# Normalising x inside its transposition: a rearranged opening of a one-core decoder layer

## The diff under test

It keeps x as loaded. For every tile VectorE scales the identity by the column of inverse roots, which gives a 128 by 128 diagonal (`row_scale`), and TensorE multiplies each 128 by 128 block of x by that diagonal in an ordinary float32 product in place of a transposition. Tiles 3, 5 and 7 are squared on VectorE, the others on ScalarE. The ada_w columns of blocks 0 and 1 come in two transfers with rows of 256 columns in place of four with rows of 128, and the third projection weight (AB) is loaded behind the first pair of ada_w blocks. The AX weight is split ahead of the first modulation, AB's after the second. Blocks 0 and 1 are split half by half, and the projection products wait for each half by itself. The `keep_clock` calls in the opening are 8 and 10 products, where they were 24 and 8; a later call of 10 goes.

```diff
@@ -144,14 +144,14 @@
         ADA_SINGLES = 2
         ADA_GROUPS = ADA_SINGLES + (KT - ADA_SINGLES) // 2
-        ada_first = sb("ada_first", o_q, [ADA_SINGLES, KT, 2 * P])
+        ada_first = sb("ada_first", o_q, [KT, 2, ADA_SINGLES * P])
         ada_pairs = [sb(f"ada_pairs{n}", o, [KT, 2, 2 * P]) for n, o in enumerate((o_k, o_v, o_q))]
         ba_split = sb("ba_split", o_w + 54 * KIB, [KT, 4 * NH], F32R)
         ba_raw = sb("ba_raw", o_w + 48 * KIB, [KT, P])
         ba_rows = sb("ba_rows", o_w + 52 * KIB, [L])
         x_lo4 = sb("x_lo4", o_z, [4, D])
         x_hi4 = sb("x_hi4", o_a, [4, D])
-        squares = sb("squares", o_w + 36 * KIB, [2, D])
+        h_early = sb("h_early", o_h, [TT, 2, KT, P])
         HF_SLOTS = 4
         hf = sb("hf", o_w + 36 * KIB, [HF_SLOTS, BANK])
@@ -480,6 +481,12 @@
             half = u // KT
             return store[:, half * TH:(half + 1) * TH, part, u % KT, :]
+        def squares(tt):
+            return h_early[:, tt, 0, :, :].rearrange("p k n -> p (k n)")
+
+        def row_scale(tt):
+            return h_early[:, tt, 1, KT - 1, :]
+
         def turn(k, half):
             return 2 * k + half
@@ -776,12 +783,11 @@
                 sp.dma_start(w_raw[:, W_SLOT[pos], :, :], win_v[:, :, W_BASE[pos]:W_BASE[pos] + P]
                              ).then_inc(raw_in(W_SLOT[pos]), 16)
-            def load_ada_first(k):
+            def load_ada_first():
                 for part in range(2):
-                    sp.dma_start(ada_first[:, k, :, part * P:(part + 1) * P],
-                                 ada_v[:, :, part * D + k * P:part * D + (k + 1) * P]
-                                 ).then_inc(s.ada_first_in[k], 16)
+                    sp.dma_start(ada_first[:, :, part, :], ada_v[:, :, part * D:part * D + ADA_SINGLES * P]
+                                 ).then_inc(s.ada_first_in[0], 16)
             def load_ada_pair(k):
@@ -794,12 +800,11 @@
             for n in range(TT // 2):
                 load_x(n)
-            load_ada_first(0)
+            load_ada_first()
             load_first(AX)
-            load_ada_first(1)
             load_first(AC)
+            load_ada_pair(2)
             load_first(AB)
-            load_ada_pair(2)
             load_ada_pair(4)
             load_ada_pair(6)
             sp.dma_start(ba_raw[:, :, :], win_v[:, :, 3 * AW + 4 * DNW + 2 * NH - P:3 * AW + 4 * DNW + 2 * NH]
@@ -1414,17 +1419,21 @@
                 act.activation(rstd[:, 2 * pair:2 * pair + 2], var[:, 2 * pair:2 * pair + 2],
                                ACT.Sqrt).then_inc(s.norm_rstd, 2)
-            for tt in range(TT):
+            def square(tt, tiles):
+
                 wait(x_in(tt), 16)
-                if tt >= 2:
-                    wait(s.norm_ss, N1 + tt - 1)
-                act.activation(squares[:, tt % 2, :], x_rows(tt), ACT.Square,
-                               accum_out=ss[:, tt:tt + 1]).then_inc(s.norm_ss, 1)
-                if tt == 1:
-                    root(0)
-                elif tt % 2 == 0 and tt > 2:
-                    root(tt // 2 - 1)
-            root(TT // 2 - 1)
+                act.activation(squares(tt), x_rows(tt), ACT.Square,
+                               accum_out=ss[:, tt:tt + 1]).then_inc(s.norm_ss, tiles)
+
+            square(0, 1)
+            square(1, 1)
+            square(2, 2)
+            root(0)
+            square(4, 2)
+            root(1)
+            square(6, 2)
+            root(2)
+            root(3)
             wait(s.cols_ready, 1)
             act.activation(c_act[:, :], col_a[:, C_C:C_C + KT], ACT.Silu).then_inc(s.c_act_ready, 1)
@@ -1438,6 +1447,11 @@
                                bias=scale1_base[:, k:k + 1]).then_inc(s.ada_mod, 1)
             def modulate(k):
+
+                def high(half):
+
+                    wait(s.norm_hf, turn(k, half) + 1)
+                    act.activation(unit(h, 0, half * KT + k), hf_unit(k, half), ACT.Copy).then_inc(s.norm_hi, 1)
                 wait(s.ada_mod, 2 * (k + 1))
                 for half in range(2):
@@ -1447,19 +1461,20 @@
                         wait(s.norm_lo, n - HF_SLOTS + 1)
                     act.activation(hf_slot(k, half), bank(TURN_BANK[half]), ACT.Identity, scale=scale1[:, k:k + 1],
                                    bias=mod[:, SH1 + k:SH1 + k + 1]).then_inc(s.norm_hf, 1)
-                for half in range(2):
-                    wait(s.norm_hf, turn(k, half) + 1)
-                    act.activation(unit(h, 0, half * KT + k), hf_unit(k, half), ACT.Copy).then_inc(s.norm_hi, 1)
-
+                    if k < ADA_SINGLES:
+                        high(half)
+                if k >= ADA_SINGLES:
+                    high(0)
+                    high(1)
+
+            proj_hi(AX, 0)
             wait(s.cols_ready, 4)
-            wait(s.norm_ss, N1 + TT)
-            proj_hi(AX, 0)
             modulation(0)
             modulate(0)
             proj_hi(AC, 0)
-            proj_hi(AB, 0)
             modulation(1)
             modulate(1)
+            proj_hi(AB, 0)
             for k in range(ADA_SINGLES, KT):
                 if k % 2 == 0:
                     modulation(k)
@@ -2054,49 +2069,72 @@
                 dve.wait_ge(s.norm_ss, count)
                 dve.tensor_scalar(var[:, cols], ss[:, cols], 1.0 / D, EPS, ALU.mult,
                                   ALU.add).then_inc(s.norm_ms, tiles)
-                dve.wait_ge(s.norm_ms, count)
+                dve.wait_ge(s.norm_ms, count + OWN_SQUARES)
                 dve.reciprocal(var[:, cols], var[:, cols]).then_inc(s.norm_inv, tiles)
-            def norm1_rows(pair):
+            def own_square(tt):
+
+                dve.wait_ge(x_in(tt), 16)
+                dve.scalar_tensor_tensor(out=squares(tt), in0=x_rows(tt), scalar=1.0, in1=x_rows(tt),
+                                         op0=ALU.mult, op1=ALU.mult,
+                                         accum_out=ss[:, tt:tt + 1]).then_inc(s.norm_ms, 1)
+
+            def first_inverse(pair, squared, done):
+
+                cols = slice(2 * pair, 2 * pair + 2)
+                dve.wait_ge(s.norm_ss, 2 * pair + 2)
+                if squared:
+                    dve.wait_ge(s.norm_ms, squared)
+                dve.tensor_scalar(var[:, cols], ss[:, cols], 1.0 / D, EPS, ALU.mult,
+                                  ALU.add).then_inc(s.norm_ms, 2)
+                dve.wait_ge(s.norm_ms, done)
+                dve.reciprocal(var[:, cols], var[:, cols]).then_inc(s.norm_inv, 2)
+
+            def scale_rows(pair):
+
                 dve.wait_ge(s.norm_rstd, N1 + 2 * pair + 2)
                 for tt in (2 * pair, 2 * pair + 1):
-                    dve.tensor_scalar(x_rows(tt), x_rows(tt), rstd[:, tt:tt + 1], None,
+                    dve.tensor_scalar(row_scale(tt), ident[:, :], rstd[:, tt:tt + 1], None,
                                       ALU.mult).then_inc(s.norm_xn, 1)
-            inverse_ms(0, N1 + 2, 2)
-            norm1_rows(0)
-            inverse_ms(2, N1 + 4, 2)
-            norm1_rows(1)
+            dve.wait_ge(s.consts_ready, 1)
+            own_square(3)
+            first_inverse(0, 0, 3)
+            own_square(5)
+            first_inverse(1, 1, 6)
             dve.wait_ge(s.rows_turned, 1)
             dve.tensor_copy(col_a[:, :], bank(0)[:, 0:NA_ROWS]).then_inc(s.cols_ready, 1)
+            scale_rows(0)
+            own_square(7)
+            scale_rows(1)
+            first_inverse(2, 4, 9)
+            first_inverse(3, 7, 11)
             dve.tensor_copy(col_b[:, :], bank(0)[:, P:P + NB_ROWS]).then_inc(s.cols_ready, 1)
             dve.tensor_copy(col_c[:, :], bank(0)[:, 2 * P:2 * P + NC_ROWS]).then_inc(s.cols_ready, 1)
+            scale_rows(2)
+            scale_rows(3)
             dve.wait_ge(s.cols_ready, 1)
             dve.scalar_tensor_tensor(out=scale1_base[:, :], in0=col_a[:, C_ADAB + SC1:C_ADAB + SC1 + KT], scalar=1.0,
                                      in1=col_a[:, C_N1:C_N1 + KT], op0=ALU.add,
                                      op1=ALU.mult).then_inc(s.cols_ready, 1)
-            for pair in (2, 3):
-                inverse_ms(2 * pair, N1 + 2 * pair + 2, 2)
-                norm1_rows(pair)
             def ada_chain(k, first, last):
                 if k < ADA_SINGLES:
-                    a, loaded, count = ada_first[:, k, :, :], s.ada_first_in[k], 32
+                    a, loaded, count = ada_first[:, :, :, k * P:(k + 1) * P], s.ada_first_in[0], 32
                 else:
-                    a = ada_pair(k).rearrange("p k a n -> p k (a n)")
-                    loaded, count = ada_pair_in(k), 64 if k == KT - 2 else 32
+                    a, loaded, count = ada_pair(k), ada_pair_in(k), 32
                 done = (ada_group(k) - 1) * KT
                 for kk in range(first, last):
                     if kk == 0:
                         dve.wait_ge(s.c_act_ready, 1)
                         dve.wait_ge(loaded, count)
```

(29 more changed lines are left out.)

## The program it belongs to

```python
mod = (c_act @ ada_w[i] + ada_b[i])[:, None, :]      # c_act = silu(c)
sh1, sc1, gt1, sh2, sc2, gt2 = jnp.split(mod, N_MOD, axis=-1)
h = rmsnorm(x, norm1_w[i]) * (1.0 + sc1) + sh1       # x * rsqrt(mean(x*x) + eps) * norm1_w
p = h @ w_in[i]
...                                                  # conv groups, gated DeltaNet, output projection
h = rmsnorm(x, norm2_w[i]) * (1.0 + sc2) + sh2
...                                                  # gated MLP with a conv, final RMSNorm
```

## Baseline

| | before |
|---|---|
| time, median of 3 | 1288.78 us |
| the profiled execution: time / span | 1286.46 us / 1284.6 us |
| PE busy (share of span) | 1213.5 us (94%) |
| DVE busy | 770.6 us (60%) |
| ACT busy | 607.4 us (47%) |
| POOL busy | 622.1 us (48%) |
| 0 to 20.4 us: PE busy, granted clock, GB/s | 8.06 us, 1.00, 311 |
| 20.4 to 32 us | 9.19 us, 0.68, 318 |
| 32 to 45 us | 10.94 us, 0.90, 346 |
| 45 to 82 us | 33.41 us, 0.95, 80 |
| 82 to 110 us | 28.00 us, 1.00, 72 |

### Its profile

One profiled execution on the slowest core, in us unless ns is written; L12 is line 12 of the kernel. 1 busy time (PEld: TensorE's weight loads), 2 busy tenths in 40 slices (PEclk: granted clock), 3 DMA queues, 4 the chain that ended last, 5 costly groups with the idle time before them and its releaser, 6 DMA issues.

```text
span 1284.6 us, 16022 instructions
## 1 busy us (share of the span) xinstructions
PE 1213.5 (94%) x5878; PEld 1009.4 (79%) x5878; DVE 770.6 (60%) x979; ACT 607.4 (47%) x852; POOL 622.1 (48%) x429
## 2 busy tenths in 40 slices
PE   5899999999997899999799999999999978999996
PEld 5678888888886798787678888888888857888885
DVE  3655345254487464546986666666666654856787
ACT  6343626345453665616654444444444324434433
POOL 2039769668952455214766566566566655000000
PEclk8999999999998999999999999999999999999998
DMA  9614342524722403010525544345535346968633
GB/s 314 198 35 121 97 111 66 131 65 116 194 54 41 165 19 136 1 33 1 199 80 164 150 129 147 116 115 164 164 118 162 119 169 219 352 216 291 214 131 131
DMA packets 177422, 174.91 MB, mean 136 GB/s; under 512 B 15999, under 2 KB 142284, under 8 KB 175692
## 3 DMA queue, kind: packets, MB, share of 16 engines
q1 hardware_dynamic: 176992, 173.90, 44.0%
q10 hardware_dynamic: 364, 0.14, 0.0%
HBM read 139.90 MB, written 34.12 MB: 135 GB/s over the span
## 4 chain that ended last, share of the span: by engine, by line
PE 63%; POOL 14%; issue 7%; DVE 6%; ACT 2%; DMA 2%; POOLq 0%; SPq 0%; ACTq 0%; DVEq 0%
PE ps L2844 18%; PE ps L2846 18%; PE ps L2845 18%; POOL ada_raw L1167 4%; POOL ada_raw L1170 3%; PE ps L3104 3%; POOL w_split L1150 3%; POOL ada_raw L1172 2%; DMA b_raw<-in_w_down_dram 1%; DVE sub_tmp L2246 1%; DVE inv_lanes L2250 1%; POOL ada_sum L1176 1%; PE ps L3134 1%; PE ps L3239 1%; PE ps L3240 1%
## 5 line engine op out<-in xcount | busy, mean ns | idle before, releaser
L2844 PE MATMUL ps<-h_p,w_units 128*128 128x512 f32 x616 | 240.7, 391 | 6.0 <-POOL w_units L1327 4.1
L2846 PE MATMUL ps<-h_p,w_units 128*128 128x512 f32 x616 | 240.4, 390 | 0.0
L2845 PE MATMUL ps<-h_p,w_units 128*128 128x512 f32 x616 | 240.2, 390 | 0.0
L2844 PE MATMUL ps<-h,w_split 128*128 128x512 f32 x448 | 178.0, 397 | 2.2 <-DVE h L2106 2.2
L2845 PE MATMUL ps<-h,w_split 128*128 128x512 f32 x448 | 176.0, 393 | 0.0
L2846 PE MATMUL ps<-h,w_split 128*128 128x512 f32 x448 | 175.7, 392 | 0.0
L1327 POOL TENSOR_TENSOR w_units<-f_units,w_units 128x512 fp32r<-128x512 f32 x88 | 121.5, 1392 | 104.3 <-ACT w_units L1874 47.4
L2844 PEld LDWEIGHTS ps<-h_p,w_units 128*128 128x128 f32 x616 | 115.9, 188 | 31.9 <-issue 7.0
L2845 PEld LDWEIGHTS ps<-h_p,w_units 128*128 128x128 f32 x616 | 115.9, 188 | 24.1
L2846 PEld LDWEIGHTS ps<-h_p,w_units 128*128 128x128 f32 x616 | 115.9, 188 | 24.1
L2844 PE MATMUL ps<-db_split,da_split 128*128 128x512 f32 x308 | 120.9, 392 | 13.4 <-ACT ps L1945 12.1
(11 more groups left out here) (386 smaller groups left out, 2392.8 us busy)
## 6 DMA issues: line engine op xcount, KB each, us to landing
w_up_raw<-in_w_up_dram SPq DMA_DIRECT2D x44, 512.0 KB, 6.0
ada_raw<-in_ada_w_dram SPq DMA_DIRECT2D x32, 512.0 KB, 4.0
w_raw<-in_w_in_dram SPq DMA_DIRECT2D x28, 512.0 KB, 5.5
a_raw<-act_dram SPq DMA_DIRECT2D x25, 512.0 KB, 6.1
t_raw<-in_w_down_dram SPq DMA_DIRECT2D x22, 512.0 KB, 4.9
act_dram<-cg SPq DMA_DIRECT2D x22, 512.0 KB, 3.2
t_dram<-t_out SPq DMA_DIRECT2D x11, 1024.0 KB, 5.2
b_raw<-t_dram SPq DMA_DIRECT2D x20, 512.0 KB, 5.8
```

Source lines behind the costliest of these rows:

```text
L2844: pe.matmul(dst, a_hi, b_hi, start=(first and n == 0), stop=False, skip_group_check=onto)
L2845: pe.matmul(dst, a_hi, b_lo, start=False, stop=False, skip_group_check=onto)
L2846: mm = pe.matmul(dst, a_lo, b_hi, start=False, stop=(last and n == len(pairs) - 1), skip_group_check=onto)
```

## A guess before measuring

TensorE was taken to pace the opening almost throughout. Columns 4 to 5.5 us earlier against a price of 4.5 to 5 us from block 2 on nearly cancel: 1288.3 us, range 1284 to 1293 us.

## On the chip

The change made the kernel slower by a quarter of a per cent: 1290.76 us, median of 12 runs (1288.81 to 1293.45), against 1287.89 us, median of 12 runs of the kernel before (1286.19 to 1291.08). The profiled execution after took 1291.06 us (span 1289.4 us).

A forecast was written before the change was run, and what follows sets the result against it.

The forecast's parts named there:

- gains and price cancel: Whole kernel: earlier starts in the opening and dearer float32 products nearly cancel; within 0.5% had chance 0.88.
- the first projection product starts 3.5 to 4.7 us earlier: Opening, blocks 0 and 1: fewer identity products, half 0 starting alone and an earlier VectorE chain bring it 3.5 to 4.7 us.
- the columns of the first pair (blocks 2 and 3) come 4 to 5.5 us earlier: Opening: the earlier first product plus up to 2 us from the removed call bring these columns 4 to 5.5 us earlier.
- The removed identity products: Ahead of the first pair's columns: the call ran 44.84 to 47.07 us, VectorE's chain ended near 45; up to 2 us gained.
- the price from block 2 on is 4.5 to 5 us: Turns from block 2 on: products cost 0.9 us more per block, half hidden for blocks 4 and 6; 4.5 to 5 us.
- TensorE idling at two places only: Opening, after the first product: TensorE idles only for the second block's low part and the first pair's columns.

## Review

### Why the prediction was wrong

It forecast that gains and price cancel: 1288.3 us, within 1284 to 1293 us, a hair faster than the 1288.78 us known before. The time fell inside the range, but the kernel became slower by 0.24% (0.13 to 0.34%). The "opening" below ends with the first product of beta and alpha, at 85.61 us before the change and 87.47 us after it.

**The main cause.** Turning a block of x by float32 products costs TensorE more than turning it by transpositions, and the rest of the change gains less than that. With products in place of transpositions and nothing else changed, the kernel before took 1289.71 us beside 1286.91 us (0.18 to 0.44% slower), and its opening ended 3.68 us later. With transpositions put back into the changed kernel (the scale by the inverse root left out), the opening ended 3.58 us earlier, 1.72 us before that of the kernel before, and the time was 1285.99 us beside 1286.91 us (0.01 to 0.26% faster). The price repeats in every execution: from the columns of blocks 4 and 5 to the end of the opening the three kernels with transpositions took 27.26 or 27.27 us, the five with products 30.05 to 30.07 us, 2.8 us more for four blocks. So the sum is: 1.72 us gained, 3.58 us paid, 1.86 us lost at the end of the opening.

**Right: the first projection product starts 3.5 to 4.7 us earlier.** The forecast rested on the eight identity products that go and on half 0 starting alone. The product started 4.18 us earlier, at 27.92 us, right behind the low part of its half (27.08 to 27.77 us). The size is that of one execution: in the three other kernels made from the changed one that keep the products it started 2.0 to 4.4 us earlier (30.09 to 27.67 us).

**Wrong: the columns of the first pair (blocks 2 and 3) come 4 to 5.5 us earlier.** This is the step that failed; they came 1.66 us earlier, at 45.41 us and not 47.07 us. Two terms were missing.

- The turn of block 1 had no price in the sum, which began at block 2. It lies between the first product and the chain that leads to the columns, and TensorE's clock was low there (0.58, against 0.99 in that turn before): 2.84 us to the next product against 0.80 us, 2.04 us lost.
- The removed identity products were counted as 2 us gained, which took VectorE's chain to be as long as before (39.12 to 45.10 us). One of its steps grew from 0.75 to 2.81 us, because the new order puts GpSimd's subtraction for AB, the third projection weight (37.59 to 39.99 us), at its side. Before, that subtraction ran while VectorE waited (it ended at 34.17 us). With AB loaded and split early the longest step was 0.75 us again, the chain to the columns took 6.14 us and not 8.20 us, and the opening ended 2.29 us earlier, at 85.18 us. With AB loaded early but split late the step stayed at 2.81 us: it is the subtraction, not the transfers.

The Trainium skill, in "SBUF — State Buffer", section "SBUF: two separate sides", says that VectorE and GpSimd share a port pair under an exclusive lock, which a VectorE operation with two SBUF inputs takes against a GpSimd operation that reads SBUF, and that the later one blocks for the other's whole instruction. The trace agrees: the step started 0.14 us behind GpSimd's operation and ended 0.55 us behind its end.

The change made a second such overlap, which no experiment took away: in VectorE's chain for block 1 a step beside GpSimd's subtraction for AX (23.46 to 25.80 us) took 2.50 us, where the others took 0.48 us. The chain started 3.16 us earlier than before (20.60 against 23.76), the columns behind it only 1.15 us earlier (26.66 against 27.81). The first projection product did not wait for it, by the rows: the low part ahead of that product waited for ScalarE's copy.

**Nearly right: the price from block 2 on is 4.5 to 5 us.** It was 3.52 us after the change. Blocks 4 to 7 cost 2.80 us in the starts of the columns and of the opening's end, as the sum had it; blocks 2 and 3 cost 0.72 us and not some 2 us. Up to the projection product behind the turn of block 3 they took 1.70 us more (7.80 against 6.10 us), and from there to the next columns 0.98 us less (4.19 against 5.17 us). This refund was not in the sum: in the kernel before, the clock fell in the turn of block 3 and was 0.72 from 50 to 56 us; after the change it was 1.00 there. The sum also began from TensorE idling at two places only; in the kernel before it waited another 1.68 us ahead of the turn of block 3, and 0.58 us inside the turn of block 2.

**The second cause, VectorE's wait, cannot by itself make the change pay.** The wait of VectorE behind GpSimd also let TensorE stand for 2.35 us, and the turn of block 2 ran at the low clock. With ten identity products put back into that wait, the columns started at 45.22 us, as without them, and the opening ended 1.32 us earlier, at 86.15 us, still 0.54 us behind the kernel before. With the wait shortened to 0.95 us by the early AB it ended at 85.18 us, 0.43 us ahead, and the time was 1288.03 us beside 1286.91 us, which is no gain. With both causes removed the opening ended at 82.26 us, and the time was 1280.24 us beside 1287.81 us.

**Left open.** The opening accounts for 1.86 us of a loss measured at 1.7 to 4.4 us. In the profiled executions of all eight kernels the time from the opening's end to the first product on the gates (306.1 us before) was alike, 220.4 to 220.5 us. From there to the last of the state products (514.6 us before) no kernel has an edit, and yet that stretch took 208.5 us before, 211.1 us after, and from 204.6 to 210.9 us in the six experiments. What lies behind it took 770.0 to 770.8 us in seven kernels and 772.2 us in the one with AB early and transpositions. What sets that stretch was not found; the ends of the opening are therefore the finer measure, but each is of one execution. How far they spread from execution to execution was not measured: one was 2 us late through a slower first turn, and the first projection product of the changed kernels moved by up to 2.4 us. The leads and lags of 0.4 to 0.5 us above are too small to be told from that; the 2.8 us of blocks 4 to 7 are not touched by it.

### What to carry to other kernels

Folding a scale into a transposition by multiplying with a diagonal takes work from VectorE and gives it to TensorE at over twice the price of the transposition (1.70 against 0.79 us for the eight tiles of one block in float32, up to the next product, at the full clock): in an opening paced by TensorE, as here, it did not pay. When an order changes, look at which GpSimd operation now runs beside each chain on VectorE, for one overlap stretched a 0.75 us step by 2 us here. And a lead at the first product is worth only what is left of it at the last wait behind which TensorE runs without a gap.

### What the runs showed of the hardware that was not expected

The price of the products was partly paid back by the clock. With transpositions the granted clock from 50 to 56 us was 0.72 (before) and 0.69 (the changed kernel with transpositions); with products it was 1.00 in the kernel before and in the changed one, through waits of the same length (1.68 us ahead of the turn of block 3). Over the 4 us from the start of that turn, the three kernels with transpositions were granted 0.57, 0.50 and 0.59, the five with products 1.00. The lines of that turn before, and then after, show the wait in brackets:

```profile
51.41 0.74 PE L2870 MATMUL ps<-ident,x_hi 128*128 128x128 f32 x4 [1.68 <-ACT hf L1448]
```

```profile
51.43 1.13 PE L2908 MATMUL ps<-h_early,x_hi 128*128 128x128 f32 x8 [1.68 <-ACT hf L1462]
```

The Trainium skill, in "TensorE: Matmul & The Clock Gate", section "Part 4: PE-mode transpose", says that transpose mode does not count as busy in the same way for the clock. These runs agree; they do not show the mechanism.

The first turn can slow down without any edit near it. In one execution of the changed kernel with only AB's load moved the wait ahead of it was 1.54 us and not 1.03 us, each half of eight records took 1.9 to 2.1 us and not 1.1 us, and the opening ended 2.14 us later than that of the changed kernel. The kernel with AB early and transpositions shows the like: four transpositions of the first turn took 1.1 us and not 0.66 us as with the transpositions alone. The profile gives a granted clock of 1.00 for both stretches, so it does not show whether the clock was the reason.
